# Second norm of a two-block transformer kernel in two halves, with the gate weights in one operand and its product a panel later

## The chip, the cores and the metric

The kernel runs on one core of a Trainium2 chip. The metric is the device time of one execution in microseconds (us). Several executions were timed, and their median is given. A profile of one further execution, taken by the hardware profiler, stands beside them.

## What is computed

Two transformer blocks work on 512 latent tokens and 256 context tokens of width 1024, in f32. The change touches the first block between its first feed-forward layer and its token mixing. Cut to that, the reference is:

```
def rms_norm(x, w):
    y = x * lax.rsqrt(jnp.mean(x * x, axis=-1, keepdims=True) + EPS)
    return y * w
def modulate(h, shift, scale):
    return h * (1.0 + scale) + shift

x   = x   + 0.5 * m_l[2] * swiglu(modulate(rms_norm(x,   norm1_w), m_l[0], m_l[1]), w1, w3, w2)
ctx = ctx + 0.5 * m_c[2] * swiglu(modulate(rms_norm(ctx, norm1_w), m_c[0], m_c[1]), w1, w3, w2)
h_lat = modulate(rms_norm(x,   norm2_w), m_l[3], m_l[4])      # the second norm
h_ctx = modulate(rms_norm(ctx, norm2_w), m_c[3], m_c[4])
p_lat, p_ctx = split(h_lat @ w_in), split(h_ctx @ w_in)       # the input projection
g_f = log_sigmoid(p[8] @ w_f + b_f) / 16                      # p[8], p[9]: 16 columns each
g_b = log_sigmoid(p[9] @ w_b + b_b) / 16
```

Behind that come retention over four heads (with rotary position embedding on the latents' queries and keys), gated linear attention over four heads with the gates g_f and g_b, the output projection, and a second feed-forward layer. The modulation vectors m_l and m_c come from a conditioning vector at the start.

## The kernel before

**Products.** Every large f32 product is made of three passes in a rounded type, fp32r: a factor is split into a high part (rounded) and a low part (what is left), and high by high, low by high and high by low are added up in PSUM. The activations' parts are called `h_hi` and `h_lo` (8 chunks of 128 channels, each 512 latent and 256 context columns), the weights' `whi` and `wlo`.

**Weights.** They come as 280 panels of 128x1024, through a ring of four slots. SyncE (SP) loads a raw panel when the low part of the panel four before it is done. ScalarE (ACT) rounds it to `whi` (`round_panel`, L575), GpSimd (POOL) subtracts to make `wlo` (`low_part`, L539), in the order of the panels, and TensorE (PE) multiplies: `panel_product` (L1859), 24 matmuls of 128x512 for a panel on the latents. ACT waits with a round until the panel four before it has been used.

**Order.** Each engine has its own program, in an order written out by hand; the engines meet at semaphores. There is no planner. An instruction that waits holds all that is behind it on its engine.

**The second norm** (`norm(norms[1])` on ACT, DVE and PE). ACT squares the chunks of x, DVE adds them up, PE makes the mean over channels with a column of ones (L1930, 12 short passes over six token tiles), ACT takes the square root (L639, a table load ahead of it), VectorE (DVE) the reciprocal (L1207), and PE spreads the factors over the partitions into PSUM (L1920). Then for each of the 8 chunks DVE multiplies x by the factor and the scale into `prod` (L1225, two buffers in turn; first the latents, then the context), ACT adds the shift and rounds to `h_hi` (L655), and DVE subtracts to make `h_lo` (L1239) for both. A chunk is announced (`h_ready`) when latents and context are done. Ahead of the norm DVE has small operations on the modulation vectors in its queue, each linked to the one before it: `add_bias` (L1168) and L1790, three of `norm_scale` (L1172), L1794 and L1795.

**The input projection.** On PE (L2024 to L2030): the first two panels of `w_in` together, latents only, chunk by chunk as the norm delivers them (`first_pair`, L1873); then `gate_step(1)`, and then the panels 2, 3, 4 ... with `gate_step(n)` behind panel n. Panels 0 to 3 are the retention's queries, 4 to 7 its gate (through Silu), 8 to 11 its keys, 12 to 15 its values.

**The gates** are a product of low rank. `gate_step(1)` on PE (L2040) multiplies the 48 columns that hold the two groups of 16 (with 16 of zeros between) by latents and context: 8 chunks x 3 passes x 2 column groups, 48 matmuls, into the PSUM banks 5 and 7. ACT copies the 48 rows to `lr_t` (L748). Behind each of the panels 2 to 5, PE makes one gate of 128 rows and 768 tokens (L2050; the loop over two halves) from 16 rows of `lr_t`, and ACT works it out: two bias adds (L756), Abs (L759), a table load and Exp (L760), a table load and Ln (L761, which signals `gate_act`); DVE finishes with two operations (L1400, L1401). These banks are used by panels that come later, so PE holds behind panel 7:

```
elif n == 7:
    pe.wait_ge(gate_act, 4)
```

**ACT's program in the projection** (L797 to L813): wait for all of `h_ready`, issue the transfer of the rotary tables, copy the gate weights' high part (L801), and then for each n: round the panels that are three ahead (`round_for`; with panel 0 the panels 2 and 3), wait for panel n on PE, evacuate it (for panels 4 to 7 with Silu, L785, and a table load ahead), and do its part of `gate_step(n)`. DVE's program (L1393 to L1421) makes the gate weights' low part (L1395), finishes the four gates, and then does the rotary embedding of queries and keys.

**The start.** SP issues the small transfers one after the other (L480 to L488), the gate matrix among them (L484), and behind them the eight of `ada_f` (L493), from which PE makes the first modulation (L1948).

## Time and profile before

| | |
|---|---|
| runs | 2107.32, 2108.80, 2111.53 us; median 2108.8 us |
| the profiled execution | span 2108.4 us from its first to its last instruction; no other time is given for it |
| mean granted TensorE clock | 0.971 of full speed |
| busy, share of the span | PE 95%, DVE 44%, ACT 36%, POOL 35% |
| POOL's largest group | L539, low parts of panels: 280 of 2502 ns, 697.4 us |
| PE's largest groups | L1859, panel products on h: 3 x 1568 matmuls, 1526.6 us |

The page names the engines PE (TensorE), PEld (its weight loads), DVE, ACT, POOL and SP. "Idle before" a group is the idle time of its engine just ahead of its instructions, with the instruction that ended it. PEclk is the granted TensorE clock as a share of 2.4 GHz, so 0.50 is 1.2 GHz. In lists of instructions the first column is the start from the beginning of the span, the second the time taken.

### The profile page before, as it was taken

The page shows a single profiled execution, that of the slowest core. Times are in us where ns is not written, and L with a number is a line of the kernel's source. Part 1 is how long each engine was busy: PE and PEld are TensorE (multiplying, and loading weights), DVE is VectorE, ACT ScalarE, POOL GpSimd, SP SyncE. Part 2 cuts the span into 40 slices and gives each one's busy share as a digit, 9 for nine tenths or more (in the row PEclk, how much of TensorE's full clock was granted, in tenths as well). Part 3 has the DMA queues.
Part 4 walks back from the last instruction along what each step waited for, and adds up shares of the span by engine and source line. Part 5 has one row for each costly group of instructions (what it writes and reads, how often), then busy time and mean ns, then how long its engine had stood idle before and what let it go on. Part 6 is the DMA issues. An engine that isn't in the chain of part 4 may idle for free.

```text
span 2108.4 us, 26505 instructions
## 1 busy us (share of the span) xinstructions
PE 1995.1 (95%) x9610; PEld 1671.0 (79%) x9610; DVE 926.9 (44%) x1353; ACT 760.0 (36%) x1062; POOL 739.2 (35%) x324
## 2 busy tenths in 40 slices
PE   4999999999989999889999999999988989999998
PEld 2999999999967875556788888877754857888886
DVE  4734267325452513784411312277995454121123
ACT  4321122112237124554342223356656354232231
POOL 1333233323314321253344443552441313453432
PEclk8999999999989999979999999999989999999999
DMA  8332244334312221002223232342230212332321
GB/s 327 120 119 81 90 150 149 100 110 159 110 42 86 73 60 49 30 1 75 70 92 108 85 107 86 104 126 62 78 110 24 87 41 80 100 110 80 110 86 64
DMA packets 53273, 197.20 MB, mean 94 GB/s; under 512 B 6304, under 2 KB 6864, under 8 KB 51408
## 3 DMA queue, kind: packets, MB, share of 16 engines
q1 hardware_dynamic: 44272, 162.98, 24.1%
q10 hardware_dynamic: 8928, 33.23, 4.4%
q8 instruction: 48, 0.79, 0.1%
q14 instruction: 25, 0.20, 0.0%
HBM read 194.09 MB, written 2.10 MB: 93 GB/s over the span
## 4 chain that ended last, share of the span: by engine, by line
PE 63%; issue 17%; DVE 8%; POOL 7%; ACT 3%; DMA 1%; SPq 0%; POOLq 0%; DVEq 0%; ACTq 0%
PE ps L1859 50%; POOL wlo L539 7%; PE ps L1873 1%; DMA ada_f<-ada_p 1%; PE ps L2113 1%; PE ps L1848 1%; PE ps L1847 1%; PE ps L1846 1%; PE ps L2185 1%; PE ps L2104 1%; PE ps L2258 1%; PE ps L2283 1%; PE ps L2268 1%; DVE rg_t L1738 1%; DVE rg_h L1742 1%
## 5 line engine op out<-in xcount | busy, mean ns | idle before, releaser
L539 POOL TENSOR_TENSOR wlo<-raw,whi 128x1024 fp32r<-128x1024 f32 x280 | 697.4, 2502 | 1290.7 <-ACT whi L575 1267.1
L1859 PE MATMUL ps<-h_hi,whi 128*128 128x512 f32 (+2 forms) x1568 | 510.9, 364 | 14.1 <-POOL wlo L539 8.3
L1859 PE MATMUL ps<-h_hi,wlo 128*128 128x512 f32 (+2 forms) x1568 | 507.9, 363 | 0.0
L1859 PE MATMUL ps<-h_lo,whi 128*128 128x512 f32 (+2 forms) x1568 | 507.8, 363 | 0.0
L575 ACT ACTIVATE whi<-raw 128x1024 fp32r<-128x1024 f32 x280 | 288.9, 1052 | 403.4 <-PE ps L1859 333.5
L1859 PEld LDWEIGHTS ps<-h_hi,whi 128*128 128x128 f32 x1568 | 288.6, 189 | 55.2 <-issue 14.3
L1859 PEld LDWEIGHTS ps<-h_lo,whi 128*128 128x128 f32 x1568 | 288.8, 189 | 33.2 <-issue 1.0
L1859 PEld LDWEIGHTS ps<-h_hi,wlo 128*128 128x128 f32 x1568 | 288.8, 189 | 32.8
L1859 PE MATMUL ps<-g_hi,whi 128*128 128x512 f32 (+1 forms) x784 | 257.3, 364 | 0.0
L1859 PE MATMUL ps<-g_lo,whi 128*128 128x512 f32 (+1 forms) x784 | 257.3, 364 | 0.0
L1859 PE MATMUL ps<-g_hi,wlo 128*128 128x512 f32 (+1 forms) x784 | 257.3, 364 | 0.0
L1157 DVE SCALAR_TENSOR_TENSOR ada_prod<-ada_w,cond_b 128x1024 bf16<-128x1024 f32 x90 | 161.7, 1797 | 44.1 <-DMA ada_w<-ada_t 33.8
L1859 PEld LDWEIGHTS ps<-g_hi,whi 128*128 128x128 f32 x784 | 144.7, 188 | 16.9
L1859 PEld LDWEIGHTS ps<-g_lo,whi 128*128 128x128 f32 x784 | 144.7, 188 | 16.8
L1859 PEld LDWEIGHTS ps<-g_hi,wlo 128*128 128x128 f32 x784 | 144.6, 188 | 16.8
L1288 DVE TENSOR_TENSOR prod<-act_a,ps 128x768 f32<-128x768 f32 (+1 forms) x44 | 36.1, 820 | 251.2 <-PE ps L1859 244.1
L689 ACT ACTIVATE g_hi<-prod 128x512 f32 (+2 forms) x44 | 32.6, 740 | 296.6 <-DVE prod L1288 296.6
L1301 DVE SCALAR_TENSOR_TENSOR x_lat<-ps,gates,x_lat 128x384 f32 (+3 forms) x72 | 38.9, 569 | 196.8 <-PE ps L1859 196.8
L1294 DVE TENSOR_TENSOR g_lo<-prod,g_hi 128x512 f32 (+1 forms) x76 | 59.9, 788 | 88.8 <-ACT g_hi L689 45.6
L1314 DVE TENSOR_TENSOR x_lat<-ps,x_lat 128x512 f32 (+1 forms) x32 | 22.1, 691 | 129.5 <-PE ps L1859 129.5
L687 ACT ACTIVATE act_a<-ps 128x768 f32<-128x768 f32 (+1 forms) x44 | 31.1, 707 | 116.3 <-PE ps L1859 108.2
L680 ACT ACTIVATE prod<-act_a 128x512 f32<-128x512 f32 x32 | 20.2, 632 | 122.1 <-DVE act_a L1290 122.1
(407 smaller groups left out, 2322.4 us busy)
## 6 DMA issues: line engine op xcount, KB each, us to landing
raw<-panels SPq DMA_DIRECT2D x280, 512.0 KB, 3.5
ada_w<-ada_t ACTq DMA_DIRECT2D x54, 512.0 KB, 4.3
ada_f<-ada_p SPq DMA_DIRECT2D x8, 1024.0 KB, 18.4
x_lat<-x_t SPq DMA_DIRECT2D x1, 2048.0 KB, 7.4
out<-x_lat SPq DMA_DIRECT2D x8, 256.0 KB, 2.2
x_ctx<-ctx_t SPq DMA_DIRECT2D x1, 1024.0 KB, 9.4
cond_b<-cond SPq DMA_DIRECT2D x1, 1024.0 KB, 23.0
ada_x<-ada_t SPq DMA_DIRECT2D x2, 512.0 KB, 21.3
```

Of the source, the lines that this page charges most:

```text
L539: pool.tensor_tensor(wlo[:, sl], raw[:, sl], whi[:, sl].bitcast(f32), ALU.subtract).then_inc(lo_done, 1)
L575: act.activation(whi[:, sl], raw[:, sl], ACT.Copy).then_inc(hi_done, 1)
L687: act.activation(dst, src, ACT.Silu).then_inc(silu_done, 1)
L689: act.activation(g_hi[:, ds(fo, T)], prod[:, b:b + T], ACT.Copy).then_inc(ghi_done, 1)
L1157: dve.scalar_tensor_tensor(out=ada_prod[:, :], in0=w, scalar=1.0, in1=cond_b[:, r * D:(r + 1) * D], op0=ALU.mult, op1=ALU.mult, accum_out= ...
L1288: dve.tensor_tensor(columns_of(prod, b, T), columns_of(act_a, b, T), outputs(4 * u + 2, T), ALU.mult).then_inc(up_evac, 1)
L1294: dve.tensor_tensor(g_lo[:, ds(fo, T)], prod[:, b:b + T], g_hi[:, ds(fo, T)].bitcast(f32), ALU.subtract)\
L1301: return dve.scalar_tensor_tensor(dst, src, gate, dst, ALU.mult, ALU.add)
L1314: ins = dve.tensor_tensor(dst, bank(2 * c), dst, ALU.add)
L1738: dve.scalar_tensor_tensor(rg_t[:, :], rg_h[:, :], 1.0, rg_t[:, :], ALU.add, ALU.mult).then_inc(rg_v, 1)
L1742: dve.tensor_tensor_scan(rg_h[:, 0:LAT], rg_r[:, 0:LAT], rg_i[:, 0:LAT], 0.0, ALU.mult, ALU.add)
L1859: ins = pe.matmul(bank(banks + b, n), wt[:, w], a[:, at_(kc, c0):at_(kc, c0) + n], start=kc == 0 and j == 0, stop=kc == n_k - 1 and j == 2)
```

## The change

It has four parts.

1. **Latents first.** `norm_parts` takes the place of `norm` for the second norm on ACT and DVE. All 8 chunks of the latents are made before the 8 of the context, and each of the 16 is announced by itself (so later counts of `xn_ready` and `h_ready` are raised).
2. **Two panels rounded ahead.** ACT rounds the panels 2 and 3 of `w_in` in `norm_parts`, ahead of the wait for the statistics and the square root; `projected(0)` rounds none.
3. **One operand.** The gate weights' parts stand side by side in `lr_both`: per chunk 112 columns, the high parts in 0 to 47, filler in 48 to 63 and the low parts in 64 to 111. ACT makes the high part and the filler (two copies), DVE the low part, between latents and context. One matmul with 112 columns takes `h_hi`, one with 48 takes `h_lo`. The result has 112 rows, the gate matrix has its 16 rows twice (at 32d and 64 + 32d) and zeros in the others, and the gate matmuls take all 112 rows, so that they add the two parts. The matrix is two tensors with a transfer each.
4. **A panel later.** The low-rank product stands behind panel 2 and not ahead of it, latents first, then the context chunk by chunk (into the banks 5 and 3); the gates stand behind the panels 3 to 6. The wait behind panel 7 is unchanged.

The core of the diff:

```
+        R_MORE = 207 * KB + 896
-        gate_sb = at("gate_sb", 256, R_VEC + 3904, rows=LR_COLS)
+        gate_sb = [at("gate_sb_f", 256, R_VEC + 3904, rows=LR_ROWS), at("gate_sb_b", 256, R_MORE + 13824, rows=LR_ROWS)]
@@ SP
-            sp.dma_start(gate_sb[:, :], gate_w).then_inc(small_loaded, 16)
+            for d in range(2):
+                sp.dma_start(gate_sb[d][:, :], gate_w[:, d * 256:(d + 1) * 256]).then_inc(small_loaded, 16)
@@ ACT
+            def norm_parts(m):
+                for p in (P_WIN + 2, P_WIN + 3):
+                    round_panel(p % RING, p // RING + 1, p - RING)
+                act.wait_ge(stats_ready, m.n + 1)
+                act.activation(rms[:, 0:TILES], bank(4, TILES), ACT.Sqrt, bias=eps_t).then_inc(root_ready, 1)
+                for j, (_, n, c0, _) in enumerate(m.segs()):
+                    for kc in range(KC):
+                        act.wait_ge(xn_ready, m.xn0 + j * KC + kc + 1)
+                        b = (kc % 2) * TOK + c0
+                        act.activation(h_hi[:, m.at(kc, c0):m.at(kc, c0) + n], prod[:, b:b + n], ACT.Identity, bias=m.B[j](kc))\
+                            .then_inc(hhi_done, 1)
+                    if j == 0:
+                        split_gates()
+            def split_gates():
+                act.wait_ge(small_loaded, 96)
+                raw_parts = lr_raw[:, :].rearrange("p (k c) -> p k c", c=LR_COLS)
+                act.activation(lr_parts[:, :, LR_COLS:64], raw_parts[:, :, 16:32], ACT.Copy)
+                act.activation(lr_parts[:, :, 0:LR_COLS], raw_parts, ACT.Copy).then_inc(lr_split, 1)
@@ ACT gate_step: lr_t behind n == 1 (was 0), gates behind n = 3 to 6 (were 2 to 5)
-                round_for(P_WIN, P_WOUT, first, n_p)
+                if n:
+                    round_for(P_WIN, P_WOUT, first, n_p)
-                act.activation(lr_hi[:, :], lr_raw[:, :], ACT.Copy).then_inc(lr_split, 1)
-            norm(norms[1])
+            norm_parts(norms[1])
@@ DVE
+            def norm_parts(m):
+                token_factors(m)
+                dve.wait_ge(rstd_ready, m.spreads + 1)
+                for j, (xs, n, c0, _) in enumerate(m.segs()):
+                    for kc in range(KC + 1):
...
+                    if j == 0:
+                        low_gates()
+            def low_gates():
+                dve.wait_ge(lr_split, 1)
+                raw_parts = lr_raw[:, :].rearrange("p (k c) -> p k c", c=LR_COLS)
+                dve.tensor_tensor(lr_parts[:, :, 64:LR_ROWS], raw_parts, lr_parts[:, :, 0:LR_COLS].bitcast(f32), ALU.subtract).then_inc(lr_lo_done, 1)
-                dve.wait_ge(lr_split, 1)
-                dve.tensor_tensor(lr_lo[:, :], lr_raw[:, :], lr_hi[:, :].bitcast(f32), ALU.subtract).then_inc(lr_lo_done, 1)
@@ PE
-                gate_step(1)
-                if n == 1:
+                if n == 2:
                     pe.wait_ge(lr_lo_done, 1)
...
+                    for j, (b, c0, nn) in enumerate(token_cols(TOK)):
+                        for kc in range(KC):
+                            if j:
+                                pe.wait_ge(h_ready, H_BEFORE[1] + KC + kc + 1)
+                            both = ((LR_ROWS, h_hi), (LR_COLS, h_lo))
+                            for rows, a in both if kc == 0 else both[::-1]:
+                                ins = pe.matmul(ps[0:rows, (5 - 2 * b) * 512:(5 - 2 * b) * 512 + nn],
+                                                lr_both[:, kc * LR_ROWS:kc * LR_ROWS + rows],
+                                                a[:, h_at(kc, c0):h_at(kc, c0) + nn], start=kc == 0 and rows == LR_ROWS,
+                                                stop=kc == KC - 1 and rows == LR_ROWS)
-                elif 2 <= n < 6:
-                    d, hp = divmod(n - 2, 2)
+                elif 3 <= n < 7:
+                    d, hp = divmod(n - 3, 2)
                     pe.wait_ge(lr_act, 1)
-                    if n >= 4:
-                        pe.wait_ge(gate_act, n - 3)
+                    if n >= 5:
+                        pe.wait_ge(gate_act, n - 4)
...
                 elif n == 7:
                     pe.wait_ge(gate_act, 4)
@@ host
-    nc = bacc.Bacc("TRN2", target_bir_lowering=False, num_devices=1)
+    nc = bacc.Bacc("TRN2", target_bir_lowering=False, num_devices=1, dynamic_dma_scratch_size=1024)
```

## Rows read from the trace of the kernel before

**Rows 1.** The page: its first line, and the chain that ended last by engine.

```profile
span 2108.4 us, 26505 instructions
...
PE 63%; issue 17%; DVE 8%; POOL 7%; ACT 3%; DMA 1%; SPq 0%; POOLq 0%; DVEq 0%; ACTq 0%
```

**Rows 2.** Windows by stage: norm and pair, low-rank product, panel 2, panels 3-7.

```profile
core 0: us, PE busy (x) PEld busy (x) DVE busy (x) ACT busy (x) POOL busy (x), PEclk, DMA share, GB/s
608.33:628.20 19.87, 14.18 (x48) 10.02 (x49) 18.22 (x33) 10.14 (x18) 0.00 (x0) 0.80 0.02 5
628.20:636.55 8.35, 8.35 (x50) 5.74 (x49) 0.00 (x0) 1.66 (x3) 4.78 (x2) 1.00 0.53 179
636.55:642.09 5.54, 5.54 (x27) 4.32 (x25) 0.00 (x0) 3.24 (x5) 3.46 (x2) 1.00 0.00 1
...
643.57:676.05 32.48, 32.48 (x133) 24.35 (x133) 4.73 (x7) 31.70 (x37) 8.46 (x3) 1.00 0.24 73
```

**Rows 3.** DVE's timeline in the second norm.

```profile
611.83 0.75 DVE L1225 SCALAR_TENSOR_TENSOR prod<-x_lat,scales,ps 128x512 f32<-128x512 f32 x1
...
614.07 0.75 DVE L1225 SCALAR_TENSOR_TENSOR prod<-x_lat,scales,ps 128x512 f32<-128x512 f32 x1
```

**Rows 4.** DVE's timeline in a later norm, of latents alone.

```profile
1025.30 1.41 DVE L1225 SCALAR_TENSOR_TENSOR prod<-x_lat,scales,ps 128x512 f32<-128x512 f32 x2 [0.74 <-PE ps L1920]
...
1027.62 0.75 DVE L1225 SCALAR_TENSOR_TENSOR prod<-x_lat,scales,ps 128x512 f32<-128x512 f32 x1
...
1029.07 0.75 DVE L1225 SCALAR_TENSOR_TENSOR prod<-x_lat,scales,ps 128x512 f32<-128x512 f32 x1
```

**Rows 5.** Windows: PE behind the norm, a later stop, and PE behind it.

```profile
611.90:616.10 4.20, 4.16 (x10) 3.32 (x11) 4.16 (x8) 1.98 (x4) 0.00 (x0) 0.50 0.00 0
775.40:778.50 3.10, 0.01 (x1) 0.00 (x0) 0.00 (x0) 3.05 (x7) 0.00 (x0) 1.00 0.00 0
779.94:783.35 3.41, 3.41 (x13) 2.92 (x12) 0.00 (x0) 0.00 (x0) 1.94 (x1) 0.50 0.06 11
```

**Rows 6.** L1168 by itself (ns min/median/max), and POOL's timeline at its first two.

```profile
L1168 DVE TENSOR_TENSOR mods<-mods,vec x3: 157/202/2256, 187.2 to 603.2; 128x8 f32<-128x8 f32 x2, 128x48 f32<-128x48 f32 x1
...
187.20 4.79 POOL L539 TENSOR_TENSOR wlo<-raw,whi 128x1024 fp32r<-128x1024 f32 x2 [11.86 <-ACT whi L575]
```

**Rows 7.** DVE's timeline ahead of the second norm.

```profile
603.47 0.17 DVE L1790 TENSOR_TENSOR mods<-mods,vec 128x16 f32<-128x16 f32 x1
603.68 0.57 DVE L1172 SCALAR_TENSOR_TENSOR scales<-mods,vec 128x8 f32<-128x8 f32 x3
...
606.50 0.19 DVE L1207 RECIPROCAL rms<-rms 128x6 f32<-128x6 f32 x1 [1.84 <-ACT rms L639]
```

**Rows 8.** ACT's timeline ahead of the norm and behind it.

```profile
602.34 1.28 ACT L639 ACT_TABLE_LOAD   x1
606.13 0.27 ACT L639 ACTIVATE rms<-ps,eps_zero 128x6 f32<-128x6 f32 x1 [2.51 <-PE ps L1930]
...
626.96 0.53 ACT L801 ACTIVATE lr_hi<-lr_raw 128x384 fp32r<-128x384 f32 x1 [1.67 <-DVE h_lo L1239]
627.39 1.99 ACT L575 ACTIVATE whi<-raw 128x1024 fp32r<-128x1024 f32 x2
```

**Rows 9.** ACT's timeline in the gates.

```profile
643.68 1.05 ACT L756 ACTIVATE gate_y<-ps,vec 128x384 f32<-128x384 f32 x2 [0.89 <-PE ps L2050]
...
660.61 1.05 ACT L756 ACTIVATE gate_y<-ps,vec 128x384 f32<-128x384 f32 x2
...
669.61 1.04 ACT L756 ACTIVATE gate_y<-ps,vec 128x384 f32<-128x384 f32 x2
...
675.00 0.85 ACT L761 ACTIVATE gate_e<-gate_e 128x768 f32<-128x768 f32 x1
```

**Rows 10.** The chain of waits at the start: SP's transfer, then the first modulation's.

```profile
2.61 0.43 SPq L484
...
11.95 24.44 DMA ada_f<-ada_p
```

More of the change, by code:

```diff
@@ L96 @@
 LR_COLS = 48
+LR_ROWS = 112
 UW = 896
@@ L171, in build @@
         rope_cs = at("rope_cs", 2 * LAT, R_TMP + 8 * KB)
-        lr_hi = at("lr_hi", KC * LR_COLS, R_ADA, f32r)
-        lr_lo = at("lr_lo", KC * LR_COLS, R_ADA + 2 * KB, f32r)
-        lr_t = at("lr_t", TOK, R_ADA + 4 * KB, rows=LR_COLS)
+        lr_both = at("lr_both", KC * LR_ROWS, R_ADA, f32r)
+        lr_parts = lr_both[:, :].rearrange("p (k c) -> p k c", c=LR_ROWS)
+        lr_t = at("lr_t", TOK, R_ADA + 4 * KB, rows=LR_ROWS)
         gate_y = at("gate_y", TOK, R_ADA + 9 * KB)
@@ L384, in build @@
                  Norm(7, LAT, (vc("norm_final_g_2"),), None, True)]
-        H_BEFORE = [sum(8 for m in norms[:n] if not m.last) for n in range(9)]
+        H_BEFORE = [sum((2 if m.n == 1 else 1) * KC for m in norms[:n] if not m.last) for n in range(9)]
         def hidden_groups():
@@ L1214, in scaled_lo @@
                     .then_inc(h_ready, 1)
+            def norm_parts(m):
[3 more added lines that the diff above has]
+                    for kc in range(KC + 1):
+                        if kc < KC:
+                            b = (kc % 2) * TOK + c0
+                            dve.scalar_tensor_tensor(prod[:, b:b + n], xs[:, kc * n:(kc + 1) * n], m.A[j](kc), bank(6 + j, n), ALU.mult, ALU.mult)\
+                                .then_inc(xn_ready, 1)
+                        if kc > 0:
+                            k = kc - 1
+                            b = (k % 2) * TOK + c0
+                            dve.wait_ge(hhi_done, H_BEFORE[m.n] + j * KC + k + 1)
+                            dve.wait_ge(xn_ready, m.xn0 + j * KC + k + 1)
+                            sl = slice(m.at(k, c0), m.at(k, c0) + n)
+                            dve.scalar_tensor_tensor(h_lo[:, sl], prod[:, b:b + n], m.B[j](k), h_hi[:, sl].bitcast(f32), ALU.add, ALU.subtract)\
+                                .then_inc(h_ready, 1)
+                            dve.wait_ge(h_ready, H_BEFORE[m.n] + j * KC + k + 1)
+                    if j == 0:
[4 more added lines that the diff above has]
+                dve.tensor_tensor(lr_parts[:, :, 64:LR_ROWS], raw_parts, lr_parts[:, :, 0:LR_COLS].bitcast(f32), ALU.subtract).then_inc(lr_lo_done, 1)
             def norm(m):
@@ L1795, in _ @@
             link(dve.tensor_scalar(gates[:, 3 * KC:4 * KC], mod(0, 8), 0.5, None, ALU.mult))
-            norm(norms[1])
+            norm_parts(norms[1])
             input_projection()
@@ L2032, in gate_step @@
             def gate_step(n):
-                if n == 1:
+                if n == 2:
                     pe.wait_ge(lr_lo_done, 1)
-                    for kc in range(KC):
-                        w = slice(kc * LR_COLS, (kc + 1) * LR_COLS)
-                        for j, (wt, a) in enumerate(((lr_hi, h_hi), (lr_hi, h_lo), (lr_lo, h_hi))):
-                            for b, c0, nn in token_cols(TOK):
-                                ins = pe.matmul(ps[0:LR_COLS, (5 + 2 * b) * 512:(5 + 2 * b) * 512 + nn], wt[:, w],
-                                                a[:, h_at(kc, c0):h_at(kc, c0) + nn], start=kc == 0 and j == 0, stop=kc == KC - 1 and j == 2)
+                    for j, (b, c0, nn) in enumerate(token_cols(TOK)):
[8 more added lines that the diff above has]
+                                                stop=kc == KC - 1 and rows == LR_ROWS)
@@ L2042, in gate_step @@
                     ins.then_inc(lr_pe, 1)
-                elif 2 <= n < 6:
-                    d, hp = divmod(n - 2, 2)
+                elif 3 <= n < 7:
+                    d, hp = divmod(n - 3, 2)
                     pe.wait_ge(lr_act, 1)
-                    if n >= 4:
-                        pe.wait_ge(gate_act, n - 3)
-                    r = slice(32 * d, 32 * d + 16)
+                    if n >= 5:
+                        pe.wait_ge(gate_act, n - 4)
                     for b in range(2):
-                        ins = pe.matmul(bank(1 + 4 * hp + 2 * b, HALF), gate_sb[r, hp * P:(hp + 1) * P],
-                                        lr_t[r, b * HALF:(b + 1) * HALF], start=True, stop=True)
+                        ins = pe.matmul(bank(1 + 4 * hp + 2 * b, HALF), gate_sb[d][:, hp * P:(hp + 1) * P],
+                                        lr_t[:, b * HALF:(b + 1) * HALF], start=True, stop=True)
```

26 lines of the change are left out of this document (13 added, 13 removed).

## The prediction

> **What bounds the kernel now.** I read the page first: of the chain that ended last, TensorE (PE) has 63% and "issue" 17% [rows 1], so a microsecond taken from PE's stream in a stage without idle PE time is a microsecond of the end. Then the windows by stage around the change [rows 2]. From the second norm's first DVE product (608.33) to the end of the first pair of panels, 19.87 us pass, in which PE is busy for 14.18 and DVE for 18.22: here DVE's norm sets the pace. The low-rank product takes 8.35 us, all PE; panel 2 takes 5.54; from there to the start of panel 8 PE is busy for every one of 32.48 us, while ACT is busy for 31.70. This last row matters most: two engines are full in it, and the change loads one and delays the other. Third, the DVE and ACT timelines give each instruction's time.
>
> The sum is made on the profiled span, 2108.4 us [rows 1]; no other time is given for that execution. It lies 0.4 under the median of the runs, 2108.8, and I add the 0.4 at the end.
>
> **Norm, latents first: -4.6.** Per chunk DVE now does two latent and two context operations: its products start at 611.83 and 614.07, a period of 2.24 us [rows 3]. The norm of latents alone that stands at 1025.30 shows the new pattern: the first h_lo is done when the next product starts, 2.32 us after the first product, and the period is 1.45 [rows 4]. So the last latent chunk is ready 2.32 + 7 x 1.45 = 12.4 us after the first product, S, and its six matmuls at 0.23 (24 of 128x512 in 5.54 us [rows 2]) end at S + 13.8. PE comes out of an idle stretch, though: from 611.90 it ran 10 matmuls in 4.20 us at a granted 0.50, the 1.2 GHz level [rows 5], 1.9 more than at 0.23 each. PE's chunk (1.38) is hardly faster than DVE's, so it makes up about 0.5 of this: the pair ends near S + 15.2 (S + 14.2 to S + 16.5). Against 19.87 that is -4.6.
>
> **Low-rank product: -2.8.** 48 matmuls, half of 512 columns and half of 256, become 16 and 16. At 0.23 for 512 columns the old product gives (8.35 - 24 x 0.23) / 24 = 0.12 for 256 [rows 2], so the new one takes 16 x 0.23 + 16 x 0.12 = 5.6: -2.8. No row has 112 columns of weights under 256 of data. If a matmul of 256 had to wait for a load like panel 2's (PEld 4.32 for 25, 0.17 [rows 2]), the product would take 6.4; below 5.6 nothing speaks for it. The context's two operations make 2.24 - 1.45 = 0.8 of the old period, so the context's chunks, behind the latents and the splitting, are ready near S + 12.4 + 0.7 + 8 x 0.8 = S + 19.5. PE asks for the first at S + 15.2 + 5.54 + 3.7 = S + 24.4: no wait. Splitting the gate weights costs ACT two copies, of which one stood at 626.96 with 0.53 [rows 8], and DVE one subtraction; the first pair and panel 2 cover them, and without that cover PE would wait some 1.5 us.
>
> **Two panels rounded ahead: +2.45.** ACT's two rounds take 1.99 [rows 8]. Put behind the last square (the table load began at 602.34), they end near 604.3, and the table load of 1.28 near 605.6; Sqrt waits for PE's statistics anyway and starts at 606.13 [rows 8]. On ACT this is free with 0.5 to spare. But each round releases a low part on POOL, so two of these, 2.4 us each, run from about 603.35 to 608.1, where POOL was idle. At that time DVE has its small operations on the modulation vectors in its queue: L1790, L1172 three times, and two more of 128x8 (L1794, L1795), 0.17 to 0.2 each and linked one behind the other, and behind them the reciprocal at 606.50 that the norm's factors need [rows 7]. What happens when such an operation meets POOL is seen once: of three operations of L1168 one took 2.256 us where another took 0.157, and that is beside two low parts (4.79) at 187.20 [rows 6]. One small operation got through per low part. So I expect L1790 to end near 605.7 and the first L1172 near 608.1, the other four behind it at 0.2 each, and the reciprocal at 608.95 instead of 606.50: S = 610.8. Ends: 0 (nothing blocked) and +3.2 (the reciprocal held for a part as well). I take 2.45, by the row that shows the same pair of instructions.
>
> By the Trainium skill, SBUF — State Buffer, "SBUF: two separate sides", the port that VectorE and GpSimd share is an exclusive lock for a whole instruction and not a split of bandwidth, where VectorE reads two SBUF inputs against a GpSimd operation that reads SBUF. The trace agrees in [rows 6]; with a mere split, at twice 0.17 for each operation, S would hardly move and the sum would be that of the first rival.
>
> The two low parts also free their slots earlier, so SP issues the next two panel transfers some 25 us sooner, in a stretch with DMA share 0.02 [rows 2]: nothing. ACT's wait for all h moves its rope transfer to about S + 19.5; DVE takes the ropes after all four gates: nothing.
>
> Together: panel 3 starts at 610.8 + 15.2 + 5.54 + 5.6 = 637.1, against 642.09: **-5.0**.
>
> **Gates a panel later: the gain is lost at panel 7.** ACT's gate (two bias adds, Abs, table, Exp, table, Ln) starts at 669.61 and ends at 675.85, 6.24 us; between two gates with a Silu panel between them, which brings a round and one more table load, 9.00 pass (660.61 to 669.61) [rows 9]. The pace of PE is less: a panel and its gate matmuls take about 7.1 (5.54 + 1.6, from 642.09 to ACT's start at 643.68). PE waits behind panel 7 for the fourth gate, and that wait is not moved. Before, the fourth gate ended at 675.85 and PE got there at 676.05: 0.2 of slack. Now the first gate follows panel 3: 637.1 + 5.54 + 1.6 = 644.2, and all three intervals have a Silu: 644.2 + 3 x 9.00 + 6.24 = 677.45. PE would arrive 33.96 after 637.1, at 671.1, and stands still for 6.4. All of PE is queued behind that wait, panel 8 first. So panel 8 starts near 677.5: **+1.45**.
>
> **The clock behind that stop: +2.0.** A stop of 3.10 us at 775.4 was followed by 3.41 us at 0.50, 13 matmuls [rows 5]; at 2.4 GHz half of that would do, so it cost 1.7. The norm's idle cost 1.9. Behind 6.4 us I take 2.0 (0.8 to 3.3).
>
> **Start: +0.5.** The gate matrix comes in two transfers. SP issues one in 0.43, on the chain, ahead of the ada transfers that the chain then waits for, 24.44 us [rows 10]. I take 0.5 (0 to 1.0). The scratch size and the new addresses move nothing: the page shows no software queue.
>
> Sum: -4.6 - 2.8 + 2.45 + 6.4 + 2.0 + 0.5 = +3.95: 2112.35 on the span, **2112.8** against the median.
>
> **Rivals.** *Small operations pass POOL.* Then S stays at 608.33, the first gate starts at 641.8, the fourth ends at 675.0, and panel 8 starts 1 us earlier than before: -1.0 + 2.0 + 0.5 = +1.5, 2110.3. For it: one of L1168's operations did pass in 0.157 [rows 6]. Chance 0.17.
>
> *The other side: the fourth gate is no later than PE.* PE then keeps its 5.0: -5.0 + 0.5 = -4.5, 2104.3. It decides from a chain of gates under 671.1 - 644.2 = 26.9 us, 6.9 a panel instead of 9.00. Nothing that ACT does in a panel is removed; only a later stretch in which PE waits for something that is not itself late could give as much back, and the 3.1 us stop at 775.4 has ACT at work [rows 5], behind PE. Chance 0.08.
>
> *The clock stays low for longer*, behind the stop and once more in the first pair, or loads bound the new 112-row product: 3 to 5 more, near 2116.5. For it: two stretches at 0.50 in [rows 5] of 3.4 to 4.2 us, neither behind a stop this long. Chance 0.17.
>
> **How the numbers follow.** The forecast as worked out has 0.55, with 2111 to 2114.5 as its own range; 0.03 is left for others. The range of 2107 to 2117 takes in the first and third rival and the bounds of lock, clock and start, and leaves out the gain. A measurement of this kernel can tell about 0.2% (4.2 us) from no change: same is 2104.6 to 2113.0, which cuts the forecast in two. Same: half of the forecast, the first rival and a little, 0.45; slower 0.46; faster, the second rival, 0.09.
>
> **What would show it.** DVE's L1790 and first L1172 at over 2 us beside POOL's low parts, the first product near 610.8; the pair ending 15 us later; PE idle for some 6 us behind panel 7 with ACT's Ln as releaser, and a granted 0.50 behind it. It is wrong if that idle time is under 3 us, or if DVE's small operations stay at 0.2.

## The result and the profile after

| | before | after |
|---|---|---|
| median of 6 runs each | 2107.24 us (2104.89 to 2111.53) | 2111.59 us (2108.71 to 2116.11) |
| ratio, 95% interval | | 1.0024 (1.0014 to 1.0035) |
| span of the profiled execution | 2108.4 us | 2110.2 us |

The change costs 5.1 us (2107.24 x 0.0024; 3.0 to 7.4). The prediction had 2112.8, 4.0 above the median that it was given. The two spans differ by 1.8 only. Two marks are used from here on to see where: **E**, the end of the last matmul of the first feed-forward layer (600.05 before, 599.62 after), and **P**, the start of PE's stop near 775 (775.41 and 779.58). From E to P, where all of the change but the start lies, it takes 175.36 us before and 179.96 after: +4.6. What follows P is the same work in both kernels, and in the 14 profiled executions of this study it takes between 1328.4 and 1334.3 us (1333.0 before, 1330.6 after). The mean granted clock of the longest is 0.970 and that of the shortest 0.975; between them the two don't go strictly together (1330.0 at 0.971). So single spans can't be compared to within some 3 us. The stretch from E to P can be followed instruction by instruction, and the medians tell of the whole.

The page of the kernel after, its span and its chain by engine; against [rows 1], PE has lost 2 points, and ACT and "issue" have one more each:

```profile
span 2110.2 us, 26485 instructions
...
PE 61%; issue 18%; DVE 8%; POOL 7%; ACT 4%; DMA 1%; SPq 0%; POOLq 0%; DVEq 0%; ACTq 0%
```

The windows of the kernel after by stage, with the columns of [rows 2] (times of PE, PEld, DVE, ACT and POOL with their counts, then the granted clock, the DMA share and GB/s):

```profile
599.62:610.28 10.66, 3.05 (x19) 2.56 (x18) 7.74 (x13) 4.38 (x6) 4.65 (x2) 0.73 0.29 80
610.28:626.28 16.00, 13.57 (x48) 11.04 (x49) 15.14 (x25) 8.27 (x14) 0.00 (x0) 0.75 0.03 14
...
631.88:637.46 5.58, 5.58 (x34) 4.28 (x32) 0.00 (x0) 1.01 (x2) 2.40 (x1) 1.00 0.46 137
637.46:669.94 32.48, 32.48 (x136) 25.22 (x135) 5.46 (x5) 28.16 (x34) 9.90 (x4) 1.00 0.22 72
669.94:678.70 8.76, 0.00 (x2) 0.00 (x1) 1.30 (x3) 8.64 (x11) 2.76 (x1) 0.67 0.21 60
678.70:682.70 4.00, 4.00 (x12) 3.42 (x13) 3.93 (x5) 3.72 (x4) 2.98 (x2) 0.50 0.00 0
```

The reader sees the whole forecast in these rows. From E to the first norm product 10.66 us pass, against 8.28 before (600.05 to 608.33), with two low parts on POOL. The first pair takes 16.00 instead of 19.87, the low-rank product 5.58 instead of 8.35 [rows 2]. Then PE stands still for 8.76 us while ACT is busy for 8.64 of them, and behind that it does 12 matmuls in 4.00 us at a granted 0.50. PE's timeline names what ended the stop, Ln of the fourth gate (L785):

```profile
678.70 1.01 PE L1907 MATMUL ps<-h_hi,whi 128*128 128x512 f32 x2 [8.76 <-ACT gate_e L785]
```

Ahead of the norm, DVE's timeline shows the lock. L1838 and L1195 are the L1790 and L1172 of [rows 7]; the operation that took 0.17 takes 2.26, and three that took 0.57 take 2.66, so that the reciprocal starts at 608.45:

```profile
603.04 2.26 DVE L1838 TENSOR_TENSOR mods<-mods,vec 128x16 f32<-128x16 f32 x1
605.34 2.66 DVE L1195 SCALAR_TENSOR_TENSOR scales<-mods,vec 128x8 f32<-128x8 f32 x3
...
608.45 0.19 DVE L1230 RECIPROCAL rms<-rms 128x6 f32<-128x6 f32 x1
...
610.28 1.41 DVE L1247 SCALAR_TENSOR_TENSOR prod<-x_lat,scales,ps 128x512 f32<-128x512 f32 x2 [1.64 <-PE ps L1968]
```

On POOL the two low parts stand beside them, and ACT's root, with the rounds ahead of it, was ready at 605.4, three microseconds before DVE took it:

```profile
602.92 4.65 POOL L542 TENSOR_TENSOR wlo<-raw,whi 128x1024 fp32r<-128x1024 f32 x2 [12.15 <-ACT whi L578]
```

```profile
601.81 1.99 ACT L578 ACTIVATE whi<-raw 128x1024 fp32r<-128x1024 f32 x2
...
605.11 0.27 ACT L644 ACTIVATE rms<-ps,eps_zero 128x6 f32<-128x6 f32 x1
```

ACT's timeline in the gates, for [rows 9]; the starts of the four gates are 10.18, 9.01 and 9.00 us apart, and the last ends at 678.64:

```profile
644.23 1.05 ACT L780 ACTIVATE gate_y<-ps,vec 128x384 f32<-128x384 f32 x2 [0.70 <-PE ps L2100]
...
654.41 1.06 ACT L780 ACTIVATE gate_y<-ps,vec 128x384 f32<-128x384 f32 x2 [1.07 <-DVE gf L1449]
...
663.42 1.05 ACT L780 ACTIVATE gate_y<-ps,vec 128x384 f32<-128x384 f32 x2
...
672.42 1.05 ACT L780 ACTIVATE gate_y<-ps,vec 128x384 f32<-128x384 f32 x2
...
677.80 0.84 ACT L785 ACTIVATE gate_e<-gate_e 128x768 f32<-128x768 f32 x1
```

### The profile page after: what moved, and what is told of

Same layout as the page of the kernel before. It is cut to its first block, busy times and chain, and to the rows that moved or that the text cites. A ratio compares the mean times of both kernels' runs of the same rounds, so it can differ in the third digit from the quotient of the medians.

```text
span 2110.2 us, 26485 instructions
## 1 busy us (share of the span) xinstructions
PE 1982.7 (94%) x9594; PEld 1666.1 (79%) x9594; DVE 933.6 (44%) x1353; ACT 762.8 (36%) x1064; POOL 739.0 (35%) x324
## 4 chain that ended last, share of the span: by engine, by line
PE 61%; issue 18%; DVE 8%; POOL 7%; ACT 4%; DMA 1%; SPq 0%; POOLq 0%; DVEq 0%; ACTq 0%
PE ps L1907 49%; POOL wlo L542 7%; PE ps L1921 2%; DMA ada_f<-ada_p 1%; PE ps L2163 1%; PE ps L1895 1%; PE ps L1894 1%; PE ps L1896 1%; PE ps L2235 1%; PE ps L2154 1%; PE ps L2333 1%; DVE rg_t L1786 1%; DVE rg_h L1790 1%; DVE s_gla L1589 1%; PE ps L2318 1%
```

## The experiments

All times against the kernel before, run on the same chip in turn with them; its median was 2107.55 to 2108.01 us in the three sessions. "E to S" is the time from E to the first norm product, "E to P" as above, both in one profiled execution of each kernel.

| run | median us | ratio (95% interval) | E to S | stop behind panel 7 | E to P |
|---|---|---|---|---|---|
| kernel before (its first profile) | | | 8.28 | none | 175.36 |
| the change | 2111.59 | 1.0024 (1.0014 to 1.0035) | 10.66 | 8.76 | 179.96 |
| change, wait cut in two | 2103.88 | 0.9977 (0.9968 to 0.9986) | 10.65 | none | 169.32 |
| change, one panel rounded ahead | 2111.42 | 1.0020 (1.0011 to 1.0029) | 8.55 | 9.90 | 179.28 |
| change, product and gates in the old places | 2106.19 | 0.9995 (0.9986 to 1.0004) | 10.64 | 3.32 | 174.88 |
| before, two panels rounded ahead | 2110.96 | 1.0018 (1.0009 to 1.0027) | 10.64 | none | 177.75 |
| change, wait cut, one panel ahead, small operations late | 2103.51 | 0.9976 (0.9967 to 0.9986) | 8.27 | none | 167.18 |
| before, one operand | 2104.97 | 0.9989 (0.9979 to 0.9999) | 7.06 | 1.07 | 171.51 |
| before, latents first | 2107.45 | 1.0000 (0.9992 to 1.0009) | 8.28 | 1.92 | 173.10 |
| change, wait cut, old places | 2099.39 | 0.9971 (0.9959 to 0.9983) | 10.65 | none | 168.42 |
| all four edits | 2101.72 | 0.9978 (0.9968 to 0.9987) | 7.94 | none | 166.22 |
| change, stop filled with matmuls | 2110.92 | 1.0016 (1.0007 to 1.0025) | 10.64 | (filled) | 178.78 |
| before, wait cut in two | 2106.92 | 1.0001 (0.9990 to 1.0012) | 7.34 | none | 174.41 |
| before, latents first, wait cut | 2103.48 | 0.9986 (0.9977 to 0.9995) | 8.28 | none | 171.48 |

**The wait behind panel 7.** The fourth gate lies in the PSUM banks 5 and 7. Panel 8 writes banks 0 and 1, panel 9 banks 2 and 3, panel 10 banks 4 and 5. So only the third gate has to be done ahead of panel 8.

```
                 elif n == 7:
-                    pe.wait_ge(gate_act, 4)
+                    pe.wait_ge(gate_act, 3)
+                elif n == 9:
+                    pe.wait_ge(gate_act, 4)
```

> The changed kernel with one wait cut in two: behind panel 7 PE waits for the third gate, and only behind panel 9, ahead of the panel that writes the fourth gate's banks, for the fourth. Theory (the stop of 8.76 us behind panel 7 is ACT's chain of gates, and with the slow clock behind it takes back what the norm and the low-rank product gained): PE is idle for less than 1 us behind panel 7, no stretch at a granted 0.50 follows there, and panel 8 starts near 670 instead of 678.70; 10 us less than the changed kernel, near 2101 to 2102 where the kernel before has 2107. Rival (ACT's work in these panels is the bound whichever wait shows it, through the rounds of the next panels): the stop moves to a wait for POOL's low part or for an evacuation a panel or two later, and the time stays within 2 us of the changed kernel.

Measured: 0.9977, 4.8 us under the kernel before and, by the two ratios, 9.9 under the change. The windows of this run from panel 3 to P show PE at work in all of them, at full clock:

```profile
637.00:669.30 32.30, 32.30 (x137) 25.30 (x137) 5.75 (x5) 28.02 (x34) 9.91 (x4) 1.00 0.23 70
669.30:678.00 8.70, 8.70 (x51) 7.53 (x51) 1.22 (x3) 8.58 (x11) 2.80 (x1) 1.00 0.19 60
678.00:768.28 90.28, 90.28 (x430) 75.41 (x428) 43.57 (x46) 20.80 (x25) 33.29 (x13) 1.00 0.25 76
```

In the 8.70 us in which PE stood still in the change it does 51 matmuls here, while ACT is as busy as there (8.58). The stop doesn't come back at a later panel: the theory stands, and the rival falls. ACT's chain of gates isn't the bound of these panels; one wait made it so.

The same cut in the kernel before, as a control:

> The kernel before with the wait behind panel 7 cut in two and nothing else. Theory (the kernel before has 0.2 us of slack at that wait, so the cut wait is worth nothing without the change): within 1 us of the kernel before, no difference in the stretch from the norm to the stop near 775. Rival (the cut wait is an improvement of its own, which the change has nothing to do with): 3 us or more under the kernel before.

Measured: 1.0001 (0.9990 to 1.0012), no difference. From E to P it shows 0.95 us less, all of it from E to S (7.34 for 8.28); the last section says why this part varies by itself. The cut wait is worth nothing without the change.

**One panel rounded ahead.**

```
-                for p in (P_WIN + 2, P_WIN + 3):
-                    round_panel(p % RING, p // RING + 1, p - RING)
+                p = P_WIN + 2
+                round_panel(p % RING, p // RING + 1, p - RING)
@@ projected(n, b)
                 if n:
                     round_for(P_WIN, P_WOUT, first, n_p)
+                else:
+                    p = P_WIN + 3
+                    round_panel(p % RING, p // RING + 1, p - RING)
```

> The changed kernel with only panel 2 rounded ahead of the norm; panel 3 is rounded behind it, in the place where both stood before. Theory (DVE's small operations wait for POOL's low parts): L1838 still takes about 2.2 us, the first of the scales 0.2; the reciprocal comes near 606.4 instead of 608.45 and the first norm product 2 us earlier; as the first gate, and with it the whole chain of gates, follows from there, panel 8 starts 2 us earlier too, and the time is 2 us under the changed kernel. Rival (the delay is ACT's, whose rounds hold its table load and square root): the reciprocal comes 1 us earlier at most, since the square root already stands at 605.11, ahead of its place before.

DVE's timeline in this run; the lines are three further down in this kernel (L1841 is L1838, L1198 is L1195):

```profile
604.05 2.25 DVE L1841 TENSOR_TENSOR mods<-mods,vec 128x16 f32<-128x16 f32 x1
606.34 0.57 DVE L1198 SCALAR_TENSOR_TENSOR scales<-mods,vec 128x8 f32<-128x8 f32 x3
...
607.36 0.19 DVE L1233 RECIPROCAL rms<-rms 128x6 f32<-128x6 f32 x1
```

One low part on POOL, one operation held: the scales take 0.57 again, as before. E to S falls from 10.66 to 8.55, as the theory had it and twice what the rival allowed. But the time doesn't follow: 1.0020 against 1.0024. PE's timeline says where part of it went, into a longer stop behind panel 7:

```profile
678.28 1.01 PE L1910 MATMUL ps<-h_hi,whi 128*128 128x512 f32 x2 [9.90 <-ACT gate_e L785]
```

The gates began 2.6 us earlier against E (42.03 us behind it, for 44.61), but panel 8 only 1.4 earlier (77.64 for 79.08), because DVE's scaling of a gate was held by POOL twice here and once in the change. Behind the longer stop PE then took 101.64 us from panel 8 to P, for 100.88. The expectation of 2 us was a miss.

**Product and gates in the old places.** The low-rank product stands behind the first pair again and the gates behind panels 2 to 5, with all else as in the change.

```
+                gate_step(1)
                 for n in range(2, WIN_ALONE):
@@ PE, gate_step (ACT's in the same way)
-                if n == 2:
+                if n == 1:
                     pe.wait_ge(lr_lo_done, 1)
...
-                elif 3 <= n < 7:
-                    d, hp = divmod(n - 3, 2)
+                elif 2 <= n < 6:
+                    d, hp = divmod(n - 2, 2)
```

> The changed kernel with one part undone: the low-rank product stands behind the first pair again and the gates behind panels 2 to 5. Theory (the later gates move ACT's chain behind PE's arrival): the first gate starts 5.5 us earlier against the first norm product, near 638.8, two of the three intervals have a Silu, and the fourth gate ends near 671; PE arrives at 670 as in the changed kernel, so that the stop behind panel 7 shrinks from 8.76 to 1 to 2 us and the clock stays up; 7 to 9 us less than the changed kernel, 3 to 4 under the one before. Rival (the product needs the context's chunks, which come last now, so that PE waits there instead): PE is idle for 3 us or more in the low-rank product, and the gain is under 5 us.

Measured: 0.9995, 6.1 us under the change and 1 under the kernel before; less than expected on both counts. The stop is there, 3.32 us for the 1 to 2 expected:

```profile
673.32 1.01 PE L1907 MATMUL ps<-h_hi,whi 128*128 128x512 f32 x2 [3.32 <-ACT gate_e L785]
```

Nor did the clock stay up as expected: behind the stop 0.59 was granted over 4 us. The first gate started at 638.84 as forecast, but the second only 10.18 us later, where it was 7.93 before: DVE's scaling of the first gate took 2.73 us here as well. PE had no idle time in the product; the rival falls. With the wait cut too, nothing is left of the difference between the places:

> The changed kernel with the wait behind panel 7 cut in two and the product and gates in their old places. Theory (the later place cost only through that wait): no idle PE time behind panel 7 in either place, and the time is within 1 us of the kernel with the wait cut alone, 2103.9. Rival (the later place helps by itself, since it leaves the context more time): PE waits for context chunks in the product, and the time is 1.5 us or more above it.

Measured: 0.9971 (0.9959 to 0.9983) against 0.9977 (0.9968 to 0.9986). The intervals overlap widely. E to P is 0.9 us shorter, but so is the first pair by itself (14.91 us for 15.90, at a granted 0.82 for 0.77), which the place of the product doesn't touch. From there to P, PE is busy all the time:

```profile
625.14:768.00 142.86, 142.86 (x672) 117.47 (x670) 55.54 (x63) 61.09 (x76) 49.15 (x19) 1.00 0.24 74
```

"A panel later" costs what the wait behind panel 7 makes of it, and nothing else that these runs can tell.

**Two panels rounded ahead, alone,** in the kernel before:

```
+            for p in (P_WIN + 2, P_WIN + 3):
+                round_panel(p % RING, p // RING + 1, p - RING)
             norm(norms[1])
@@ projected(n, b)
-                round_for(P_WIN, P_WOUT, first, n_p)
+                if n:
+                    round_for(P_WIN, P_WOUT, first, n_p)
```

> The kernel before with one part of the change alone: panels 2 and 3 are rounded ahead of the second norm. Theory (lock): DVE's small operations wait for two low parts, the first norm product starts 2.4 us later against the end of the first feed-forward layer, nothing gives it back, and the time is 2 to 3 us above the kernel before. Rival (the lock only shows where other work is moved too, or the norm's slack takes it): within 1 us of the kernel before.

Measured: 1.0018 (1.0009 to 1.0027), 3.8 us above the kernel before, with 2.4 more from E to P. DVE's timeline of this run:

```profile
602.00 2.26 DVE L1793 TENSOR_TENSOR mods<-mods,vec 128x16 f32<-128x16 f32 x1
604.30 2.65 DVE L1175 SCALAR_TENSOR_TENSOR scales<-mods,vec 128x8 f32<-128x8 f32 x3
...
609.23 0.75 DVE L1228 SCALAR_TENSOR_TENSOR prod<-x_lat,scales,ps 128x512 f32<-128x512 f32 x1 [1.64 <-PE ps L1923]
```

The same two operations are held by the same times, with nothing else of the change in the kernel: the theory stands.

**One operand, alone,** in the kernel before (the operand `lr_both`, the two copies and the subtraction as in the change, in the place of `lr_hi` and `lr_lo`; gate matrix and gate matmuls as in the change):

```
-                        for j, (wt, a) in enumerate(((lr_hi, h_hi), (lr_hi, h_lo), (lr_lo, h_hi))):
+                            both = ((LR_ROWS, h_hi), (LR_COLS, h_lo))
+                            for rows, a in both if kc == 0 else both[::-1]:
```

> The kernel before with one part of the change alone: the gate weights' parts in one operand, in the old place and the old order of the norm (32 matmuls instead of 48, gate matmuls of 112 rows, two gate transfers). Theory (the product is PE time in a stage without idle PE time): it takes 5.6 us instead of 8.35, the two copies ahead of it cost 0.5, and the fourth gate, which had 0.2 us of slack, takes back 0.5: 2 to 2.5 us under the kernel before, less by 1 to 2 where DVE's scaling of a gate loses a race for the port to POOL. Rival (112 columns load so slowly that the loads set the pace): the product takes 7 us or more and the time is within 1 us of the kernel before.

Measured: 0.9989 (0.9979 to 0.9999), 2.3 us under the kernel before, as expected. The product takes 5.85 us, so the rival falls, and the fourth gate ends 1.07 us after PE has got to it. Of the 3.9 us less from E to P, 1.2 lie ahead of the first norm product, where the edit changes nothing; the last section says why.

```profile
671.14 0.62 PE L1865 MATMUL ps<-h_hi,whi 128*128 128x512 f32 x2 [1.07 <-ACT gate_e L764]
```

**Latents first, alone,** in the kernel before (`norm_parts` without the two rounds, the product of 48 matmuls in banks 5 and 3, each chunk with a wait for its context part):

```
-            norm(norms[1])
+            norm_parts(norms[1])
@@ PE, gate_step(1)
+                        pe.wait_ge(h_ready, H_BEFORE[1] + KC + kc + 1)
```

> The kernel before with one part of the change alone: all latent chunks of the second norm ahead of the context's; rounds, product (48 matmuls, into the banks 5 and 3) and gates in their old places. Theory (PE waited for DVE's context operations): the first pair ends 16.0 us after the first norm product instead of 19.87, the product then finds its context chunks ready, and 3.5 to 4 us less than the kernel before come out, down to 2 where the fourth gate is late. Rival (the rounds of panels 2 and 3, which wait for the last context chunk, come too late without the rounding ahead): PE waits for a low part ahead of panel 2 for 2 us or more, and the gain is under 2 us.

Measured: 1.0000 (0.9992 to 1.0009). The first pair ended 16.07 us after the first product (608.39 to 624.46), as expected, and PE had no wait ahead of panel 2, so the rival falls. But only 2.3 us of it stand at P, and none in the time, where 2 to 4 were expected: a miss. DVE's timeline and PE's show where the rest went: the scaling of the first gate, held, and a stop behind panel 7.

```profile
647.24 2.73 DVE L1440 TENSOR_SCALAR gf<-gf 128x768 f32<-128x768 f32 x1
```

```profile
674.35 0.61 PE L1898 MATMUL ps<-h_hi,whi 128*128 128x512 f32 x2 [1.92 <-ACT gate_e L778]
```

With the wait cut in this kernel (the same two lines as in the first run):

> The kernel before with the latents first, as in the run of that part alone, and the wait behind panel 7 cut in two. Theory (the part alone showed no gain because ACT's chain of gates then held PE behind panel 7 for 1.9 us, after DVE had lost a race for the port to POOL): no stop there, 175.36 - 3.9 = 171.5 us from the end of the first feed-forward layer to the stop near 770, and 3 to 4 us under the kernel before. Rival (the context's chunks, pushed behind the latents, cost elsewhere what the latents gain): the time stays within 1 us of the kernel before with no stop behind panel 7.

Measured: 0.9986 (0.9977 to 0.9995), 3.0 us under the kernel before; no stop; 171.48 us from E to P, where 171.5 was expected. The latents' gain was there, 3.9 us from E to P, and the wait had taken 1.6 of it. The intervals of this run and the one without the cut just overlap (0.9977 to 0.9995, 0.9992 to 1.0009), so that this rests on the two traces more than on the times.

**The slow clock behind the stop.** 36 matmuls of 128x512 whose results nothing uses, into the bank that panel 8 then starts anew:

```
                 elif n == 7:
+                    pe.wait_ge(win_evac, 5)
+                    for k in range(36):
+                        pe.matmul(bank(0), h_hi[:, 0:P], h_hi[:, h_at(k % KC, 0):h_at(k % KC, 0) + LAT], start=True, stop=True)
                     pe.wait_ge(gate_act, 4)
```

> The changed kernel with 36 more matmuls of 128x512, whose results nothing uses, ahead of the wait behind panel 7, so that PE works through most of the stop of 8.76 us. Theory (the slow clock behind the stop is part of its price): the granted clock stays at 1.00 behind panel 7, panels 8 and 9 lose the 1.5 us that they took longer, and the time is 1 to 2 us under the changed kernel although PE has more to do. Rival (the clock falls there for another reason): a granted 0.50 shows within 15 us behind the wait all the same, and the time is that of the changed kernel or above it.

The windows of this run, over the stop and the 4 us behind it:

```profile
670.20:678.90 8.70, 8.15 (x36) 6.40 (x35) 1.25 (x2) 8.58 (x11) 2.82 (x1) 1.00 0.20 60
678.95:682.95 4.00, 4.00 (x23) 3.49 (x24) 3.93 (x5) 3.72 (x4) 3.00 (x2) 1.00 0.01 4
```

23 matmuls in 4.00 us at a granted 1.00, where the change did 12 at 0.50. From panel 8 to P it takes 99.52 us here, 100.88 in the change and 99.36 in the kernel before: the slow clock cost 1.4 to 1.5 us. The ratio, 1.0016 against 1.0024, goes the same way (1.7 us), but the two intervals overlap. The other stops behind panel 7 differ in this: over the 4 us behind those of 1.07 and 1.92 us (one operand alone, latents first alone) 1.00 was granted, and behind those of 3.32 and 9.90 us 0.59 and 0.50.

**Lock and stop both gone.** First with the later places: wait cut, one panel ahead, and the three small operations that only later layers need behind the norm:

```
-            norm_scale(4, 0, 7, "norm3_w")
-            link(dve.tensor_copy(gates[:, 2 * KC:3 * KC], mod(0, 5)))
-            link(dve.tensor_scalar(gates[:, 3 * KC:4 * KC], mod(0, 8), 0.5, None, ALU.mult))
             norm_parts(norms[1])
+            norm_scale(4, 0, 7, "norm3_w")
+            link(dve.tensor_copy(gates[:, 2 * KC:3 * KC], mod(0, 5)))
+            link(dve.tensor_scalar(gates[:, 3 * KC:4 * KC], mod(0, 8), 0.5, None, ALU.mult))
```

> The changed kernel with the wait behind panel 7 cut in two, one panel alone rounded ahead of the norm, and the three small operations that only later layers need (one L1195, L1842, L1843) put behind the norm. Theory (with no stop behind panel 7, PE paces everything from the norm on, so that what the lock costs ahead of the norm is paid in full): the first norm product comes about 8.0 us behind the end of the first feed-forward layer instead of 10.65, and the time is 2.5 us under the kernel with the wait cut alone, near 2101.3 where the kernel before has 2107.8. Rival (panel 3's late round takes the place of the lock): PE waits for POOL's low part ahead of panel 3, and the time stays within 1 us of the wait cut alone.

Then with the old places as well:

> The changed kernel with all four edits at once: the wait behind panel 7 cut in two, product and gates in their old places, one panel alone rounded ahead, three small operations of DVE behind the norm. Theory (stop and lock are the two costs of the change, and each is gone): no stop behind panel 7, first norm product 7 to 8.3 us behind the end of the first feed-forward layer, and 8 to 9 us from there to the stop near 770 less than the kernel before; 2100 to 2102 where it has 2108. Rival (what the lock costs is hidden behind something later, as the run with the late small operations showed no gain over the cut wait): the stretch is as long as with the cut wait and the old places, 168.4, and the time the same, within 1 us.

The windows of the run with all four edits, from E to the first product, the first pair, and from there to P; PE is busy for all of the last one:

```profile
599.19:607.13 7.94, 3.30 (x19) 2.81 (x18) 5.12 (x10) 3.43 (x5) 2.34 (x1) 0.78 0.13 26
607.13:622.71 15.58, 13.15 (x49) 10.75 (x50) 14.76 (x24) 7.93 (x14) 0.00 (x0) 0.78 0.06 22
622.71:765.41 142.70, 142.70 (x672) 117.49 (x670) 55.55 (x65) 61.76 (x76) 51.34 (x20) 1.00 0.25 78
```

E to P is 2.1 us shorter than with the cut wait alone in the one pair of kernels (167.18, 169.32) and 2.2 in the other (166.22, 168.42), as the theory has it. PE has no stop ahead of panel 3 either, so the rival that the late round takes the lock's place falls. But the ratios don't show the 2 us: 0.9976 against 0.9977, and 0.9978 against 0.9971. The expectation of 2.5 us in the first run is a miss; in the second the stretch came 9.1 us shorter than before, for the 8 to 9 forecast, and the time stands where it stood without these edits, which is half of what the rival said. Either the 2 us are lost in the spread of the medians (an interval is about 4 us wide), or something behind P gives them back. In the profiled executions what follows P is 0.1 us longer in the one pair (1334.3 for 1334.2) and 0.9 in the other (1329.9 for 1329.0), too little to give back 2; but that part varies by 6 us from execution to execution, so it stays open.

## Why the prediction was right, and where it was off

The direction, the size and the mechanism held: two gains, both given back, the larger part at a wait that the change left where it was. Whether it would count as slower the prediction left at even odds (0.46 and 0.45), and the measured 1.0024 (1.0014 to 1.0035) lies astride the 0.2% that it named. Point by point, on the marks of the two profiles:

- **Norm, latents first.** Forecast -4.6, measured 16.00 for 19.87, -3.9. DVE kept to the forecast or a little under it (its last latent chunk was ready at 622.17, 11.9 us after the first product, for 12.4), but the part of the slow clock that is not made up was too small. PE's first matmul started at 612.71, and from there to 626.28 it had no gap: 13.57 us for 48 matmuls, 2.5 more than at 0.23 each. So PE sets the pace here and not DVE, and 2.2 of the 2.5 are left in the end (16.0 for the 13.8 that the forecast has without them), where the forecast left 1.4. How much it is differs by execution: to the end of its last matmul the pair takes 14.9 us (granted clock 0.82) to 16.5 (0.74) in the ten kernels with the latents first, 16.2 in the change, and 19.9 to 20.0 in the four with the old order.
- **Low-rank product.** Forecast 5.6, measured 5.58. The rival of loads that set the pace falls, with PEld busy for 4.28.
- **The lock.** Forecast +2.45, measured 10.66 - 8.28 = +2.4, by the two operations named and for the times named. The rounds alone in the kernel before give the same 2.4. The first rival (small operations pass POOL) falls. By the Trainium skill, SBUF — State Buffer, "SBUF: two separate sides", the port that VectorE and GpSimd share is held by one for a whole instruction. The trace agrees: operations of 0.17 us took 2.26 beside low parts of 2.3.
- **Panel 3.** Forecast 5.0 us earlier, measured 4.2 against E (37.84 us behind it for 42.04, the end of panel 2 in the kernel before, which the forecast takes as its mark).
- **The stop.** Forecast 6.4, measured 8.76, the term of the sum that was most mis-sized, in two halves. PE got to the wait earlier than I took: I gave the 32.48 + 1.48 us of the kernel before to the panels 3 to 7, but with gate matmuls of 112 rows a panel and its gate take 6.76 us, for 7.15 before (from one gate's first matmul to the next one's), and the way took 32.48. And the gates took longer: I gave all three intervals 9.00 us, but the first was 10.18, because DVE's scaling of the first gate was held by POOL. I had looked for the lock only ahead of the norm. So panel 8 came 3.1 us later against E (79.08 for 76.00), not 1.45.
- **The clock behind the stop.** Forecast 2.0, measured 1.5 (100.88 for 99.36 from panel 8 to P), and 0.2 with the stop filled. The third rival, with 3 to 5 us more by a clock that stays low, falls.
- **The start.** Forecast 0.5. The last of the first modulation's products on PE begins at 37.55 for 36.43 in the two timelines behind this list; over all 14, it begins between 36.43 and 36.65 in the five kernels with one gate transfer, and between 37.00 and 37.55 in the nine with two. That is about 0.7. The nine also have the other scratch size and addresses, so that the transfer isn't shown to be its cause. How much of it reaches E can't be seen: E itself lies between 598.59 and 600.64, and neither group is clearly ahead. No run had the change without the second transfer.
- **Sum.** From E to P: -3.9 - 2.8 + 2.4 + 8.8 - 1.5 (the shorter way of PE to the wait) + 1.5 = +4.5, against 4.6 measured. With the start that makes the 5.1 of the ratio, within its interval. Of the 2.4 us by which the stop was larger than forecast, 1.5 are PE's earlier arrival and cancel by themselves. What is left, panel 8 later by 1.6 us than forecast, was offset in part by the clock's 0.5, and that offset is luck.

PE's timeline of the kernel after at the start of the first pair, and DVE's at its last latent chunk:

```profile
612.71 0.77 PE L1921 MATMUL ps<-h_hi,whi 128*128 128x512 f32 x1 [2.47 <-DVE h_lo L1255]
```

```profile
621.42 0.75 DVE L1255 SCALAR_TENSOR_TENSOR h_lo<-prod,mods,h_hi 128x512 fp32r<-128x512 f32 x1 [0.18 <-ACT h_hi L649]
```

PE's timeline at the start, of the kernel before and of the one after:

```profile
36.43 1.94 PE L1948 MATMUL ps<-ada_f,cond_w 128*32 128x512 f32 x8 [1.42 <-DMA ada_f<-ada_p]
```

```profile
37.55 1.94 PE L1996 MATMUL ps<-ada_f,cond_w 128*32 128x512 f32 x8 [0.55 <-DMA ada_f<-ada_p]
```

The rival on the other side named the right condition: the fourth gate no later than PE. It isn't met in the change, and ACT's chain didn't get shorter. But PE can be let past that wait, and the four kernels of the change in which it is are 4.6 to 6.1 us faster than the one before.

## What to carry to other kernels

Before work is moved so that an engine gets to a wait earlier, find out what the wait is for and how much slack it has: here it had 0.2 us, for the fourth gate it protected banks that only panel 10 writes, two panels after the one that it held, and it took back more than both gains together had brought. Rounding ahead, or any work on GpSimd that is moved into an idle stretch of it, also has to be looked at from VectorE's side: an operation of 0.2 us that sits in a dependent chain can wait for one of 2.4. And a term that is settled by which of two engines comes first by some hundredths of a microsecond should stand in a forecast with both of its values.

## What was not expected

**A race for the port decided by less than 0.1 us.** DVE's scaling of a gate (128x768, one input, 0.56 us alone) starts at about the time of POOL's next low part. In the kernel before both started at 650.95: DVE took 0.56 and POOL 2.83. In the change POOL started at 651.51 and took 2.39, and DVE, at 651.59, took 2.73. DVE's and POOL's timelines of the kernel before:

```profile
650.95 0.56 DVE L1401 TENSOR_SCALAR gf<-gf 128x768 f32<-128x768 f32 x1
```

```profile
650.95 2.83 POOL L539 TENSOR_TENSOR wlo<-raw,whi 128x1024 fp32r<-128x1024 f32 x1 [7.60 <-ACT whi L575]
```

and of the kernel after:

```profile
651.59 2.73 DVE L1449 TENSOR_SCALAR gf<-gf 128x768 f32<-128x768 f32 x1
```

```profile
651.51 2.39 POOL L542 TENSOR_TENSOR wlo<-raw,whi 128x1024 fp32r<-128x1024 f32 x1 [7.39 <-ACT whi L578]
```

ACT's next gate waited 1.07 us for it there, 2.49 in the run with the old places. With starts within 0.01 us of each other it isn't settled who gets through: at 650.95 it was DVE, and in the run with one panel rounded ahead it was POOL (669.13, DVE's scaling at 669.14 took 2.75). It is an operation with one input, where the prediction had only thought of two. The trace of the kernel before had shown it beside the row that the prediction read as the only one of its kind: behind L1168, next to the second of the two low parts at 187.20, one of two operations with one input took 2.330 us and the other 0.172 (the row gives min, median and max in ns):

```profile
L1786 DVE TENSOR_SCALAR gates<-mods x2: 172/1251/2330, 189.7 to 192.1; 128x8 f32<-128x8 f32 x2
```

**The norm's statistics at either clock.** The 12 passes of the mean take 2.72 us in the kernel before and 1.50 after, at a granted 0.50 and 1.00: the place of the slow stretch behind PE's stop at E differs by execution. In the kernels that round nothing ahead, E to S varies with them from 7.06 to 8.28. PE's timelines, before and after:

```profile
603.37 2.72 PE L1930 MATMUL ps<-ones_k,act_a 128*128 128x1 f32 x12 [3.32 <-DVE act_a L1181]
```

```profile
602.95 1.50 PE L1978 MATMUL ps<-ones_k,act_a 128*128 128x1 f32 x12 [3.32 <-DVE act_a L1204]
```

With two panels rounded ahead, E to S is 10.64 to 10.66 in all six such runs, whichever clock the statistics had: there the lock ends last. So the price of the lock is 2.4 to 3.6 us by the execution that it is compared with, and the 2.45 of the forecast was the price against a slow one.
